# Expert rows added in HBM by the scatter, in place of rows picked twice and summed on TensorE

## What was changed

The weights, divided by ALPHA, are laid out per expert by the same place matrices (`weight_table`). ScalarE multiplies each expert's rows by them as it copies them out. The scatter adds into `f_rows`, which starts as a copy of `h`, and each scatter waits until the one before has landed. `combine` loads one row block instead of two and has no products; its epsilon is divided by the square of ALPHA.

```diff
             load_expert(1)
+            for b in range(TB):
+                sp.dma_start(d["f_rows"][P * b:P * (b + 1), :], h[:, b, :]).then_inc(keep["f_stored"], 16)
...
+            def weight_table():
+                pe.wait_ge(weights_laid, 1)
+                pe.wait_ge(token_ready, 1)
+                for b in range(TB):
+                    for n in range(2):
+                        last = pe.matmul(bank_table[:, 0:EXPERTS], place[:, b, n, :], of_weight[:, b, n, :],
+                                         start=(b == 0 and n == 0), stop=(b == TB - 1 and n == 1))
+                last.then_inc(weights_turned, 1)
...
-            keep_busy(22)
+            keep_busy(11)
+            weight_table()
+            keep_busy(3)
...
             def scatter(j):
                 g.wait_ge(y_taken, j + 1)
-                g.indirect_dma_start(out=d["y_choice"], out_offset=bass.IndirectOffsetOnAxis(ap=choice[:, j:j + 1], axis=0),
+                if j == 0:
+                    g.wait_ge(keep["f_stored"], 16 * TB)
+                else:
+                    g.wait_ge(y_stored[(j - 1) % 2], 16 * ((j + 1) // 2))
+                g.indirect_dma_start(out=d["f_rows"], out_offset=bass.IndirectOffsetOnAxis(ap=token[:, j:j + 1], axis=0),
                                      in_=y_rows[:, j % 2, :], in_offset=None,
-                                     bounds_check=2 * TOK - 1, oob_is_err=False).then_inc(y_stored[j % 2], 16)
+                                     bounds_check=TOK - 1, oob_is_err=False, compute_op=ALU.add).then_inc(y_stored[j % 2], 16)
...
-                act.copy(y_rows[:, par, :], bank_d[:]).then_inc(y_taken, 1)
+                act.activation(y_rows[:, par, :], bank_d[:], ACT.Copy, scale=row_weight[:, bass.ds(j, 1)]).then_inc(y_taken, 1)
...
-                for n in range(2):
-                    sp.dma_start(picked[:, b, n, :], d["y_choice"][TOK * n + P * b:TOK * n + P * (b + 1), :]).then_inc(picked_in[b][n], 16)
+                sp.dma_start(rows[:, b, :], d["f_rows"][P * b:P * (b + 1), :]).then_inc(rows_in[b], 16)
...
-                    v.wait_ge(summed, 2 * b + x + 1)
-                    v.bn_stats(stats[:, b, 6 * x:6 * x + 6], bank_y[b % 4][:, cols])
+                    v.bn_stats(stats[:, b, 6 * x:6 * x + 6], rows[:, b, cols])
```

More of the change, by code:

```diff
@@ L1059, in route @@
         m_hi, m_lo, const, h = keep["x_hi"], keep["x_lo"], keep["const"], keep["h"]
+        row_weight = keep["row_weight"]
         eid, hot, over, expd, weights, soft = keep["eid"], keep["hot"], keep["over"], keep["expd"], keep["weights"], keep["soft"]
@@ L1080, in route @@
         above_count, spare_f = sb("above_count", [1, EXPERTS, TB - 1]), sb("spare_f", [1, 1])
-        column, choice_id = keep["column"], sb("choice_id", [P, 2 * TB])
+        column, token_id = keep["column"], sb("token_id", [P, TB])
         work, rank = sb("work", [P, 2, 2, EXPERTS]), sb("rank", [P, 2, TB])
-        place, of_block = sb("place", [P, TB, 2, P]), sb("of_block", [P, TB, 2, 2 * EXPERTS])
-        empty = sb("empty", [P, 2 * EXPERTS])
-        choice, token = keep["choice"], keep["token"]
+        place, of_block, of_weight = sb("place", [P, TB, 2, P]), sb("of_block", [P, TB, 2, EXPERTS]), sb("of_weight", [P, TB, 2, EXPERTS])
+        empty = sb("empty", [P, EXPERTS])
+        token = keep["token"]
         ps = keep["ps"]
@@ L1099, in route @@
             "picked", "shifted_ready", "both_ready", "prefixed", "blocks_placed", "placed", "table_done", "token_ready", "consts_done"))
-        exp_done, weights_ready = sem("exp_done"), sem("weights_ready")
+        exp_done, weights_ready, weights_laid, weights_turned = (sem(n) for n in (
+            "exp_done", "weights_ready", "weights_laid", "weights_turned"))
         SMALL = 16 * 7
@@ L1192, in table @@
                 for n in range(2):
-                    last = pe.matmul(bank_table[:, 0:2 * EXPERTS], place[:, b, n, :], of_block[:, b, n, :],
+                    last = pe.matmul(bank_table[:, 0:EXPERTS], place[:, b, n, :], of_block[:, b, n, :],
                                      start=(b == 0 and n == 0), stop=(b == TB - 1 and n == 1))
@@ L1258, in scalar @@
             act.wait_ge(weights_ready, 1)
-            act.activation(keep["diag_alpha"], ident, ACT.Copy, scale=ALPHA)
             for b in range(TB):
                 for n in range(2):
-                    last = act.activation(keep["diag"][:, b, n, :], ident, ACT.Copy, scale=weights[:, n, b:b + 1])
-            last.then_inc(keep["diag_ready"], 1)
+                    last = act.activation(of_weight[:, b, n, :], hot[:, n, b, :], ACT.Copy, scale=weights[:, n, b:b + 1])
+            last.then_inc(weights_laid, 1)
             act.activation(scratch[:, 2:3], scratch[:, 0:1], ACT.Silu)
@@ L1270, in blocks @@
                 for n in range(2):
-                    for x, which in enumerate((TB * n + b, b)):
-                        last = g.tensor_scalar(of_block[:, b, n, EXPERTS * x:EXPERTS * (x + 1)], const[:, C_EXPERT:C_EXPERT + EXPERTS],
-                                               picks[:, b, n:n + 1], choice_id[:, which:which + 1], ALU.is_equal, ALU.mult)
+                    last = g.tensor_scalar(of_block[:, b, n, :], const[:, C_EXPERT:C_EXPERT + EXPERTS],
+                                           picks[:, b, n:n + 1], token_id[:, b:b + 1], ALU.is_equal, ALU.mult)
                 last.then_inc(blocks_placed, 1)
@@ L1296, in vector @@
             v.memset(shifted[:], 0.0)
-            v.tensor_scalar(choice_id[:], const[:, C_TOKEN:C_TOKEN + 2 * TB], 1.0, None, ALU.add)
-            v.memset(keep["eps2"], EPS)
+            v.tensor_scalar(token_id[:], const[:, C_TOKEN:C_TOKEN + TB], 1.0, None, ALU.add)
+            v.memset(keep["eps2"], EPS / ALPHA ** 2)
             v.memset(eps[:], EPS).then_inc(consts_done, 1)
@@ L1374, in vector @@
             for n in range(2):
-                for x, which in enumerate((TB * n + b, b)):
-                    v.tensor_scalar(of_block[:, b, n, EXPERTS * x:EXPERTS * (x + 1)], const[:, C_EXPERT:C_EXPERT + EXPERTS],
-                                    picks[:, b, n:n + 1], choice_id[:, which:which + 1], ALU.is_equal, ALU.mult)
+                v.tensor_scalar(of_block[:, b, n, :], const[:, C_EXPERT:C_EXPERT + EXPERTS],
+                                picks[:, b, n:n + 1], token_id[:, b:b + 1], ALU.is_equal, ALU.mult)
             select(TB - 2, TB)
@@ L1383, in vector @@
             v.drain()
-            v.tensor_tensor(soft[:, 2, :], soft[:, 0, :], soft[:, 1, :], ALU.mult)
+            v.scalar_tensor_tensor(soft[:, 2, :], soft[:, 0, :], ALPHA, soft[:, 1, :], ALU.mult, ALU.mult)
             v.drain()
@@ L1390, in vector @@
             v.wait_ge(table_done, 1)
-            v.tensor_scalar(empty[:], bank_table[:, 0:2 * EXPERTS], 0.0, float(NONE), ALU.is_equal, ALU.mult)
+            v.tensor_scalar(empty[:], bank_table[:, 0:EXPERTS], 0.0, float(NONE), ALU.is_equal, ALU.mult)
             v.drain()
-            v.scalar_tensor_tensor(token[:, 0:EXPERTS], bank_table[:, EXPERTS:2 * EXPERTS], -1.0, empty[:, EXPERTS:2 * EXPERTS], ALU.add, ALU.add).then_inc(token_ready, 1)
-            v.scalar_tensor_tensor(choice[:, 0:EXPERTS], bank_table[:, 0:EXPERTS], -1.0, empty[:, 0:EXPERTS], ALU.add, ALU.add)
+            v.scalar_tensor_tensor(token[:, 0:EXPERTS], bank_table[:, 0:EXPERTS], -1.0, empty[:], ALU.add, ALU.add).then_inc(token_ready, 1)
             v.tensor_copy(over[:], bank_c[:, 0:EXPERTS * (TB + 1)].rearrange("p (b e) -> p b e", e=EXPERTS))
@@ L1408, in vector @@
                 v.tensor_tensor(up_lo[:, t, :], keep["up_raw"][0][:, t, :], up_hi[:, t, :].bitcast(F32), ALU.subtract).then_inc(keep["up_lo_done"], 1)
+            v.wait_ge(weights_turned, 1)
+            v.tensor_copy(row_weight[:, 0:EXPERTS], bank_table[:, 0:EXPERTS]).then_inc(keep["row_weight_ready"], 1)
         return {"sync": sync, "tensor": tensor, "scalar": scalar, "gpsimd": gpsimd, "vector": vector}
@@ L1426, in run_experts @@
         aT_hi, aT_lo = sb("aT_hi", [P, 2, P], F32R), sb("aT_lo", [P, 2, P], F32R)
-        choice, token = keep["choice"], keep["token"]
+        token, row_weight, weights = keep["token"], keep["row_weight"], keep["weights"]
         ps = keep["ps"]
@@ L1566, in down @@
                 wait(pe, y_taken, j)
+                if isinstance(j, int) and j == 0:
+                    pe.wait_ge(keep["row_weight_ready"], 1)
                 for k in range(2):
@@ L1598, in stretch @@
                 pe.wait_ge(y_taken, j1)
-                pe.wait_ge(keep["diag_ready"], 1)
-                for b in range(4):
-                    keep["residual"](pe, b)
             def lay_out_spare():
@@ L1636, in store @@
                 wait(act, y_stored[par], 16 * n)
-                act.copy(y_rows[:, par, :], bank_d[:]).then_inc(y_taken, 1)
+                if isinstance(j, int) and j == 0:
+                    act.wait_ge(keep["row_weight_ready"], 1)
```

(41 more changed lines are left out.)

## The program it belongs to

```python
gates = zeros((T, N_EXPERTS)).at[arange(T)[:, None], expert_id].add(weights)   # two experts a row
def expert_step(acc, ws):
    wgu, wd, g = ws
    a, b = split(x @ wgu, 2, axis=-1)
    return acc + g[:, None] * ((silu(a) * b) @ wd), None
...
return layer_norm(ALPHA * h + f, ln2_g, ln2_b)
```

## Where the time went without the edit

| profiled execution | |
|---|---|
| its span | 1179.0 us (the runs: 1181.52 us) |
| TensorE, VectorE, ScalarE, GpSimd busy | 98%, 63%, 51%, 7% |
| HBM read, written | 200.19 MB, 32.71 MB |
| chain, 1100 to 1180 us: loads of `picked`, `L1814` products | 6.4%, 20.7% |

### One profiled run, no edit

The page is one execution under the profiler, slowest core; times in us unless marked ns, Lnnn a source line. Parts: engine busy times, 40 slices in busy tenths (PEclk is TensorE's granted clock), DMA queues, the critical chain, the costliest instruction groups (busy, mean ns, idle before and its releaser), DMA issues. The chain is left out here.

```text
span 1179.0 us, 20110 instructions
## 1 busy us (share of the span) xinstructions
PE 1151.9 (98%) x7145; PEld 1021.2 (87%) x7145; DVE 738.6 (63%) x1353; ACT 597.0 (51%) x1007; POOL 87.3 (7%) x91
## 2 busy tenths in 40 slices
PE   8999999999999999999999999899999999999997
PEld 8999999999999999899988999787788888888863
DVE  3326355365454653646555865656999999889945
ACT  3233343433434334343465733313688888888952
POOL 0000000000000000000000000011222222222113
PEclk9999999999999999999999999999999999999999
DMA  6623425325252152432623335722799999999916
GB/s 203 170 78 106 113 64 153 94 58 147 76 151 76 53 151 79 137 94 59 168 73 88 102 103 186 257 90 104 276 372 353 361 357 375 374 368 376 372 60 267
DMA packets 178484, 210.64 MB, mean 179 GB/s; under 512 B 14054, under 2 KB 141543, under 8 KB 178428
## 3 DMA queue, kind: packets, MB, share of 16 engines
q1 hardware_dynamic: 155440, 188.07, 48.2%
q10 hardware_dynamic: 13644, 10.77, 2.9%
q0 software_dynamic: 9344, 11.03, 2.7%
HBM read 200.19 MB, written 32.71 MB: 198 GB/s over the span
## 5 line engine op out<-in xcount | busy, mean ns | idle before, releaser
L349 PE MATMUL bank_u<-x_hi,w_hi 128*128 128x320 f32 (+1 forms) x1024 | 326.6, 319 | 0.4 <-DVE x_lo L788 0.4
L350 PE MATMUL bank_u<-x_lo,w_hi 128*128 128x320 f32 (+1 forms) x1024 | 318.9, 311 | 0.0
L351 PE MATMUL bank_u<-x_hi,w_lo 128*128 128x320 f32 (+1 forms) x1024 | 318.0, 311 | 0.0
L349 PEld LDWEIGHTS bank_u<-x_hi,w_hi 128*128 128x128 f32 x1024 | 192.5, 188 | 8.6 <-issue 7.1
L350 PEld LDWEIGHTS bank_u<-x_lo,w_hi 128*128 128x128 f32 x1024 | 192.9, 188 | 0.0
L351 PEld LDWEIGHTS bank_u<-x_hi,w_lo 128*128 128x128 f32 x1024 | 192.7, 188 | 0.0
L783 DVE TENSOR_TENSOR w_lo<-w_raw,w_hi 128x1024 fp32r<-128x1024 f32 x80 | 97.8, 1222 | 114.7 <-ACT w_hi L554 114.0
L554 ACT CAST w_hi<-w_raw 128x1024 fp32r<-128x1024 f32 x80 | 83.5, 1043 | 42.0 <-issue 28.3
L1550 PE MATMUL banks<-w_hi_space,xT_hi 128*128 128x512 f32 x256 | 102.5, 400 | 0.0
L1552 PE MATMUL banks<-w_hi_space,xT_lo 128*128 128x512 f32 x256 | 99.9, 390 | 0.0
L1551 PE MATMUL banks<-w_lo_space,xT_hi 128*128 128x512 f32 x256 | 99.8, 390 | 0.0
(11 more groups left out here) (294 smaller groups left out, 2164.4 us busy)
## 6 DMA issues: line engine op xcount, KB each, us to landing
w_raw<-in_w_in SPq DMA_DIRECT2D x64, 512.0 KB, 4.2
first_up<-in_w_gate_up SPq DMA_DIRECT2D x16, 2048.0 KB, 12.4
second_up<-in_w_gate_up SPq DMA_DIRECT2D x16, 2048.0 KB, 12.4
first_down<-in_w_down SPq DMA_DIRECT2D x16, 1024.0 KB, 11.8
second_down<-in_w_down SPq DMA_DIRECT2D x16, 1024.0 KB, 11.5
k_cache<-in_cache_k SPq DMA_DIRECT2D x16, 512.0 KB
v_cache<-in_cache_v SPq DMA_DIRECT2D x16, 512.0 KB
w_raw<-in_w_branch SPq DMA_DIRECT2D x16, 512.0 KB, 4.4
```

What stands on the lines that cost most here:

```text
L349: pe.matmul(out, w_hi[:, u % 2, k, :], x_hi[:, k, cols], start=(k == 0), stop=False)
L350: pe.matmul(out, w_hi[:, u % 2, k, :], x_lo[:, k, cols], start=False, stop=False)
L351: last = pe.matmul(out, w_lo[:, u % 2, k, :], x_hi[:, k, cols], start=False, stop=(k == KT - 1))
```

## Forecast, written ahead of the run

TensorE and full DMA engines were taken to bound the experts almost level, then a plain chain the end. 1181.5 - 6 (end) + 1.5 (last scatter) + 7 (adding reads) + 1 (row copy) is 1185 us, between 1174 and 1208.

## Measured

The kernel now needs 3.1% more time.

The changed kernel takes 1217.65 us (median of 4, 1217.47 to 1218.43) against 1181.52 us, a ratio of 1.0306 (1.0294 to 1.0318): 36 us slower. The profiled executions take 1215.6 and 1179.0 us. The copy of each expert's result out of PSUM into `y_rows` (32 times) cuts both traces into three parts.

A forecast was written before the change was run, and what follows sets the result against it.

The forecast's parts named there:

- Direction: Whole kernel: slower than before, 1185 us expected against 1181.5; chance of slower 0.54, faster 0.33, within 0.2% 0.13.
- the price lies in the experts' stretch: Experts' stretch: each scatter now also reads the rows it adds to, on full DMA queues; some 7 us more.
- about half of it, some 7 us of 290, should show up as time: Experts' stretch: about half of the scatters' added 4.7% DMA load becomes time, some 7 us of 290.
- The share itself: Experts' stretch: the second read costs half of the 9.4% that gathers and scatters take of the DMA engines, 4.7%.
- The order of the scatters: Experts' stretch: each scatter waits for the one before; landing, 7.8 us at the median, holds every expert if past 9.4.
- a long upper range: Whole kernel: range stretched upwards to 1208 us in case waiting scatters hold every expert.
- The end: After the last expert: products leave the chain, loads halve, VectorE sets the end at about 3.25 us a block; saves about 6 us.
- the last scatter: After the last expert: the last scatter must also read its target, adding 1.5 us.
- 1.28 us for every centring: End, VectorE: one centring of 1.28 us in each block's about 3.25 us.
- The copy of the normalised rows: Beside the first gather: writing the normalised rows a second time, 2.6 MB, adds about 1 us.

## Afterwards

### Why the prediction was wrong

**The main cause: an adding scatter takes twice the room on DMA engines that are already full, and unevenly.** In the packet records a 4 KB packet of an adding scatter mostly holds its engine for 327 ns or more, a plain one for 159. The kernel before with nothing changed but the adding scatter (its slots filled beforehand) took 1214.95 us instead of 1181.8; the changed kernel with only the adding taken out took 1188.55 instead of 1217.65. So 29 of the 36 us are the adding. Most of it needs no read of the target: the kernel before with each plain scatter issued twice, two packets of 159 ns for a row, took 1209.32 us.

**Direction: right.** The prediction said that the price lies in the experts' stretch and outweighs what the end gives back. The price was there, four times as large as forecast; the gain at the end did not come.

**The step that failed: "about half of it, some 7 us of 290, should show up as time".** The share itself was well sized: 1280 rows at 168 ns more over 16 engines are 13.4 us, 4.6% of 290. What showed was 28.5 us, twice the whole, where half was forecast. The sum took a mean over 16 engines, but a load of weights ends with its slowest engine.

The packet records show how the rows fall: a plain scatter of 29 rows, alone on the queues, starts 8, 7, 7 and 7 packets in steps of about 0.16 us, one of 30 rows 8, 8, 7 and 7, one of 9 rows 3, 2, 2 and 2, as if four neighbouring places of an expert's table of 128 went to one engine. From the 33rd place on, rows seem to fall on the engines that have four already: in the changed kernel's scatter of 36 rows the last four packets start one behind another, 2.48, 2.96, 3.43 and 3.91 us after the first, and one of 56 rows never has more than nine packets under way and starts its last after 3.9 us, where one of 30, alone on the queues, does so after 1.8. Tables are filled from the front, and experts differ widely, from 4 to 110 rows. Each of the 15 experts with 36 rows or more so puts eight packets on the busiest engine, one with 35 rows puts seven, and each of the 16 with fewer puts four, always on the same engine: 191 packets, at 168 ns 32.1 us, a little more than the 28.5 that showed. This is an estimate from the records, which do not name the engine; for the plain scatter issued twice it gives 30.4 us, and 24.4 showed. With the tables of odd experts filled from the far end the same count gives 100 packets and 16.8 us, the changed kernel's loads of weights landed in 10.5 us instead of 15.6, and its experts took 300.5 us instead of 318.2. The count also suggests that this engine was the limit before: 191 gathered and 191 scattered rows at 159 ns are 61 us, and the weights held a mean engine for 238 us, together about as long as the stretch of 289.7 us. No run spreads the rows in the kernel before.

**The order of the scatters: feared, not guilty here.** The prediction made it the reason for a long upper range. The scatter did land after 9.8 us, beyond the 9.4 us of an expert before, yet the experts had slowed to 10.3 us (318.2 / 31) by the weights. The order alone, put into the kernel before, gave 1182.01 us, a ratio of 1.0003. It is the next limit: with the load spread over the engines, TensorE waited for gathers that stood behind the waiting scatters. The Trainium skill, in "DMA: Bandwidth & Descriptors", section "Rules for kernel authors", says that an accumulating DMA reads its target and writes it later, and that nothing holds the bytes in between, so that another write that lands there meanwhile is lost. No run here shows that, since none let two adding scatters to the same rows overlap.

**The end: forecast 6 us saved, less 1.5 for the last scatter; measured 2.3 us longer.** VectorE did start early, 3.6 us after the loads' issue against 6.8. But the prediction took 1.28 us for every centring. Before, it read the block from PSUM; now both tensors it reads lie in SBUF, and beside GpSimd's addition (2.34 us) it takes 2.93 to 3.00 us, 3.06 us for the two halves of the last block. That is a new wait which the trace books as busy time. Without GpSimd's addition all are back at 1.28 us, and the end takes 30.9 us instead of 37.4: 4.2 less than before, close to the 4.5 forecast. The Trainium skill, in "VectorE: DVE Perf Modes", section "Two Vector instructions with no wait between them", says that a Vector instruction with two SBUF tensor inputs reads one of them through an interface shared with GpSimd; the trace agrees, with 1.28 us alone and 2.9 beside GpSimd. The last scatter cost 2.4 us more up to the loads' issue (1179.26 to 1185.40 against 1144.87 to 1148.60): it landed after 4.46 us instead of 2.69, and it was issued some 0.6 us later after its copy, for it also waits for the one before.

**The copy of the normalised rows: +1 us forecast, 5.8 measured.** 2.6 MB stand in front of the first gather, which lands after 7.63 us instead of 3.92. TensorE ran out of fill-in matmuls (the kernel's `keep_busy`), and its granted clock fell. The windows of the changed kernel (us; busy PE, PEld, DVE, ACT, POOL; granted clock, DMA share, GB/s):

```profile
...
830.00:835.00 5.00, 3.69 (x26) 2.88 (x24) 3.23 (x4) 1.93 (x5) 2.60 (x2) 1.00 1.03 416
835.00:840.00 5.00, 2.82 (x11) 2.63 (x12) 0.88 (x2) 1.17 (x2) 0.07 (x1) 0.63 0.77 295
840.00:845.00 5.00, 5.00 (x21) 4.13 (x20) 2.98 (x5) 1.16 (x2) 1.58 (x2) 0.69 0.50 139
...
```

Before, the granted clock was 1.00 in all three, and so it was with the table filled long before, which has the same fewer fill-in matmuls. A clock of 0.63 to 0.69 as a mean of 5 us is a mixture of the two levels, 2.4 and 1.2 GHz; the fall came with 3.5 us of waiting for the gather, and eight turns of rows took 1.98 us instead of 1.22. With the table filled long before (and with input rows), the first copy came at 853.6 us instead of 860.0, but the experts took 3.5 us more, and the kernel 1214.54 us instead of 1217.65: of what is lost at the start, 3.1 us count in the end; why the experts took longer stays open.

### What to carry to other kernels

Where DMA engines are full, size a small transfer by what it adds to the busiest engine, not to the mean of 16, and by the real row counts, not by their mean: rows that always sit at the front of a table load the same engines, and large loads finish with those. An adding scatter is no free sum; count its packets at about twice a plain one, and its wait for the one before as a chain. When a tile moves from PSUM to SBUF, look which engines read SBUF beside it before carrying over its old duration.

### What was not expected of the hardware

- Adding packets that run alone hold their engine for 328 ns or more, the first ones of a scatter up to 1.24 us (the changed kernel's scatter of 30 rows); plain ones take 0.16 us each.
- A table of up to 64 rows, filled from the front, seems to load only eight of the 16 engines: the scatter of 56 rows had at most nine packets under way at a time.
- GpSimd is held longer by issuing an adding scatter: 1.55 us or more an instruction against 0.97 to 1.08.
- An instruction held up by another engine's use of SBUF shows no wait: 1.28 us of work is recorded as 2.93 us of busy time.
